# A three-layer block on one Trainium2 core: decay rates of the delta layer in column quarters right behind the scaled input, and the mixer's first slabs and input split inside the last head

### What is the reference?

```python
hx = modulate(rms_norm(x, norm_pre_mix[l]), sh1, sc1)      # h * (1 + scale) + shift; the context likewise
p = h @ w_in
f_in = p[..., OFF_F:OFF_Q]
beta = jax.nn.sigmoid(p[..., OFF_B:OFF_A])                 # 16 columns: 2 directions x 8 heads
a = p[..., OFF_A:OFF_G]                                    # 16 columns
g = -jnp.exp(a_log) * jax.nn.softplus(a + dt_bias)         # log decay rates
gates = jax.nn.sigmoid(p[..., OFF_G:])
o_f, s_f = chunk_gated_delta(q, k, v, g[:, :, 0], beta[:, :, 0], init_states[0])   # both directions
y_f = fourier_mix(f_in) @ w_fourier
y_d = o @ w_dn
return (gates[:, :, 0] * y_f + gates[:, :, 1] * y_d) @ w_out
```

### What does the change do?

It has two parts, one at each end of the delta block.

**At the start.** `w_beta_alpha` and `decay_rows` are loaded in `front()`, between the context and slab 1, at fixed places at the top of SBUF. Scaling `hT` moves out of `front()` to the top of the delta block's ACT and DVE lists, so the barrier comes before it. The decay products swap their sides: the 32 weight columns are stationary and 128 tokens of `h_fm` stream, x's four token groups in the four column quarters of bank 4, the context's two in two quarters of bank 5, with a wait for each scaled tile `k`. The results lie feature-major, so DVE copies them to `level_w` and PE turns them back into bank 0, behind the projection of q. The loads of `level_masks` and `diagonal` have a semaphore of their own (`e_lev`), waited for where the masks are used.

**At the end.** In the last head ACT makes the high part of `hT` (`h_high_early`, 8 casts of 128x512, two behind each of the first four `v_new` copies), and POOL the low part (8 subtractions). SP loads the mixer's slab 0 when the last projection is done and slab 1 after the last `ada_rows`; DVE splits both behind L1349. The mixer block then begins with none of this.

```diff
                         for j in range(4):
                             if j == 1:
                                 sp.dma_start(ct[:], d["ctx"][0].rearrange("(t p) n -> p t n", p=P)).then_inc(s_lc, 16)
+                                sp.dma_start(wba[:], win[:, :, OFF_B:OFF_G]).then_inc(e_ld, 16)
+                                sp.dma_start(rows[:, 0, :], d["a_log"].rearrange("a b c -> a (b c)").broadcast_to([P, 16])).then_inc(e_ld, 16)
+                                sp.dma_start(rows[:, 1, :], d["dt_bias"].rearrange("a b c -> a (b c)").broadcast_to([P, 16])).then_inc(e_ld, 16)
                             sp.dma_start(slabs[:, j], w_ada[:, 2 * j:2 * j + 2, 0:2048]).then_inc(s_w[j], 16)
...
-                        for e in range(2):
-                            dve.wait_ge(s_ev[e], 6)
-                        for k in range(KT):
-                            h = hT[:, k, 0:SEQ]
-                            nc.vector.tensor_scalar(h, h, wsc[:, 0, k:k + 1], shf[:, 0, k:k + 1], ALU.mult, ALU.add).then_inc(s_out, 1)
...
-                e_ld, e_mm, e_dv, e_ac = map(sem, "decay_loads decay_products decay_dve decay_act".split())
+                e_lev, e_sx, e_sc, e_wp, e_ws, e_mm, e_dv, e_ac = map(sem, (
+                    "level_masks_loaded x_scaled ctx_scaled decay_raw decay_raw_stored decay_products decay_dve decay_act").split())
+                hearly = nc.alloc_sbuf_tensor_at("h_high_early", [P, KT, SEQ], F32R, offset=place[cin.name] + 512)
+                hearly_low = rounded(hT)
+                d_hi, d_lo = sem("h_early_high"), sem("h_early_low")
...
-                        sp.dma_start(wba[:], win[:, :, OFF_B:OFF_G]).then_inc(e_ld, 16)
-                        sp.dma_start(rows[:, 0, :], d["a_log"].rearrange("a b c -> a (b c)").broadcast_to([P, 16])).then_inc(e_ld, 16)
-                        sp.dma_start(rows[:, 1, :], d["dt_bias"].rearrange("a b c -> a (b c)").broadcast_to([P, 16])).then_inc(e_ld, 16)
-                        sp.dma_start(lev[:], d["k_lev"]).then_inc(e_ld, 16)
-                        sp.dma_start(diag[:], d["k_diag"]).then_inc(e_ld, 16)
+                        sp.dma_start(lev[:], d["k_lev"]).then_inc(e_lev, 16)
+                        sp.dma_start(diag[:], d["k_diag"]).then_inc(e_lev, 16)
...
                         ada_slab(HD - 1, 1)
                         sp.wait_ge(ev["projected"].s, 5 * HD)
                         sp.sem_inc(ring.used[0], 4)
+                        ring.load_split(sp, 0)
+                        sp.wait_ge(s_ap, 2 * HD)
+                        ring.load_split(sp, 1)
...
-                        pe.wait_ge(e_ld, 80)
-                        for c in range(TT):
+                        pe.wait_ge(e_ld, 48)
+                        for b, c0, nt, ready in ((4, 0, TX, e_sx), (5, TX, TC, e_sc)):
                             for k in range(KT):
-                                last = nc.tensor.matmul(bank[0][:, 32 * c:32 * c + 32], hT[:, k, c * P:(c + 1) * P], wba[:, k, :],
-                                                        start=(k == 0), stop=(k == KT - 1))
-                        last.then_inc(e_mm, 1)
-                        pe.wait_ge(ring.ready[0], 16 * ring.n[0] + 64)
-                        for piece in ("q", "ctx", "k", "v", "z"):
+                                pe.wait_ge(ready, k + 1)
+                                for i in range(nt):
+                                    last = nc.tensor.matmul(bank[b][32 * i:32 * i + 32, 0:P], wba[:, k, :], hT[:, k, (c0 + i) * P:(c0 + i + 1) * P],
+                                                            start=(k == 0), stop=(k == KT - 1))
+                            last.then_inc(e_wp, 1)
+                        pe.wait_ge(ring.ready[0], 64)
+                        project("q", 0, 8)
+                        pe.wait_ge(e_ws, 2)
+                        nc.tensor.transpose(bank[0][:, 0:P], Ws[:, 0, :], ident)
+                        nc.tensor.transpose(bank[0][:, P:192], Ws[0:64, 1, :], ident[0:64, 0:64]).then_inc(e_mm, 1)
+                        for piece in ("ctx", "k", "v", "z"):
                             if piece == "v":
                                 ev["conv_in_filled"].wait(pe, 0, 3)
                             if piece == "z":
                                 ev["conv_in_filled"].wait(pe, 0, 4)
                             project(piece, 0, 8 * len(PIECES[piece]))
+                        pe.wait_ge(e_lev, 32)
                         pe.wait_ge(e_dv, 13)
...
+                                if not more and s < 4:
+                                    for k in (2 * s, 2 * s + 1):
+                                        nc.scalar.copy(hearly[:, k, :], hT[:, k, 0:SEQ]).then_inc(d_hi, 1)
...
+                        for k in range(KT):
+                            c = hT[:, k, SEQ:SEQ + CTX]
+                            nc.scalar.activation(c, c, ACT.Identity, scale=wsc[:, 1, k:k + 1], bias=shf[:, 1, k:k + 1]).then_inc(e_sc, 1)
...
+                            else:
+                                for k in range(KT):
+                                    pool.wait_ge(d_hi, k + 1)
+                                    nc.gpsimd.tensor_tensor(hearly_low[:, k, 0:SEQ], hT[:, k, 0:SEQ], hearly[:, k, :].bitcast(F32), ALU.subtract).then_inc(d_lo, 1)
...
+                        for k in range(KT):
+                            c = hT[:, k, 0:SEQ]
+                            nc.vector.tensor_scalar(c, c, wsc[:, 0, k:k + 1], shf[:, 0, k:k + 1], ALU.mult, ALU.add).then_inc(e_sx, 1)
                         nc.vector.memset(cin[:], 0.0).then_inc(s_pad, 1)
...
                         link = Link(dve, e_dv)
+                        dve.wait_ge(e_wp, 1)
+                        nc.vector.tensor_copy(Ws[:, 0, :], bank[4][:, 0:P]).then_inc(e_ws, 1)
+                        dve.wait_ge(e_wp, 2)
+                        nc.vector.tensor_copy(Ws[0:64, 1, :], bank[5][0:64, 0:P]).then_inc(e_ws, 1)
                         dve.wait_ge(e_mm, 1)
...
+                        dve.wait_ge(e_lev, 32)
                         with dve.Fori(0, HD - 1) as h:
                             turn(h, True)
                         turn(HD - 1, False)
                         dve.wait_ge(s_aa, 16)
                         nc.vector.tensor_tensor(gtrow[:, 0], gtrow[:, 0], gtrow[:, 1], ALU.mult).then_inc(s_af, 1)
+                        for q in range(2):
+                            ring.split(dve, q)
...
-                        for q in range(2):
-                            ring.load_split(sp, q)
                         sp.dma_start(dfc[:], d["k_dft_c"]).then_inc(m_ld, 16)
                         sp.dma_start(dft[:], d["k_dft_t"]).then_inc(m_ld, 16)
                         for q in range(2, len(plan_mix) + 2):
...
-                        h_ready = lambda m: pe.wait_ge(m_sh, 4) if m == 0 else None
+                        h_ready = lambda m: pe.wait_ge(d_lo, KT) if m == 0 else None
                         slab_products(pe, ring, 0, bank[0:4], *fm((hhr, hTr)), m_f, 4, before=h_ready)
...
-                        for half in range(2):
-                            ring.split(dve, half)
-                            c = slice(4 * half, 4 * half + 4)
-                            split_all(dve, m_sh, hhr[:, c, :], hT[:, c, 0:SEQ], hTr[:, c, 0:SEQ], 2 * half)
                         for half in range(2):
```

More of the change, by code:

```diff
@@ L332, in build @@
         cs32 = sb(delta, "c_silu", [P, KT, 32])
+        wba = nc.alloc_sbuf_tensor_at("w_beta_alpha", [P, KT, 32], F32, offset=SBUF_TOP - 1024)
+        rows = nc.alloc_sbuf_tensor_at("decay_rows", [P, 2, 16], F32, offset=SBUF_TOP - 1152)
+        e_ld = sem("decay_loads")
         PIECE_AT = (OFF_Q, OFF_K, OFF_V, OFF_Z)
@@ L423, in _ @@
                         act.wait_ge(s_rw, 1)
[L424 to L430 removed]
+                        nc.scalar.copy(mrow[:], bank[1][:]).then_inc(s_re, 1)
                         act.wait_ge(s_fold, 128)
@@ L490, in _ @@
                         for i in range(4):
-                            last = nc.tensor.transpose(bank[0][:, i * P:(i + 1) * P], rows[:, i * P:(i + 1) * P], ident)
+                            last = nc.tensor.transpose(bank[0][:, i * P:(i + 1) * P], mrow[:, i * P:(i + 1) * P], ident)
                         last.then_inc(s_rt, 1)
@@ L675, in first_mixer @@
                 VN = sb(ph, "v_new", [P, 2, 2, P])
-                wba = sb(ph, "w_beta_alpha", [P, KT, 32])
-                rows = sb(ph, "decay_rows", [P, 2, 16])
                 ada = ring.bufs[1][:, 0:2048]
@@ L1369, in first_mixer @@
                 fT = sb(ph, "fourier_in_fm", [P, 4, SEQ])
+                hh = sb(ph, "h_high", [P, KT, SEQ])
+                assert place[hh.name] == early
                 fa = sb(ph, "fourier_channels", [P, TX, 4, 2 * P])
```

30 lines of the change are left out of this document (13 added, 17 removed).

### What does the profiler show before the change?

The page is one execution under the profiler, slowest core; times in us unless marked ns, Lnnn a source line. Parts: engine busy times, 40 slices in busy tenths (PEclk is TensorE's granted clock), DMA queues, the critical chain, the costliest instruction groups (busy, mean ns, idle before and its releaser), DMA issues. The chain is left out here.

```text
span 2781.3 us, 37935 instructions
## 1 busy us (share of the span) xinstructions
PE 2423.2 (87%) x14782; PEld 1875.8 (67%) x14782; DVE 1389.9 (50%) x2365; ACT 880.2 (32%) x1975; POOL 524.4 (19%) x384
## 2 busy tenths in 40 slices
PE   5999999999975998679999579998669999999777
PEld 3555555555554676568888468886569989999535
DVE  2355655565554243479992233443344455554363
ACT  2223232233220100033331134554035565555110
POOL 0324332433230000014340000000001111111031
PEclk7999999999997999889999779999889999999768
DMA  6111111111002222223333202220122223222101
GB/s 239 53 32 38 53 60 31 37 53 53 15 16 80 76 88 90 61 61 104 93 94 103 73 25 71 62 60 2 55 64 61 65 67 85 75 69 77 38 24 61
DMA packets 221542, 178.34 MB, mean 64 GB/s; under 512 B 11876, under 2 KB 196947, under 8 KB 218223
## 3 DMA queue, kind: packets, MB, share of 16 engines
q1 hardware_dynamic: 220912, 176.32, 21.1%
q10 hardware_dynamic: 511, 0.37, 0.0%
HBM read 174.57 MB, written 2.10 MB: 64 GB/s over the span
## 5 line engine op out<-in xcount | busy, mean ns | idle before, releaser
L243 PE MATMUL bank<-dsw_slabs_r,dsw_h_high_r 128*128 128x384 f32 x1536 | 401.7, 342 | 14.9 <-DVE dsw_slabs_r L2417 11.8
L782 PE MATMUL bank<-h_fm,slab_ring 128*128 128x512 f32 (+1 forms) x768 | 315.3, 534 | 9.0 <-DVE inverse_t L1253 6.5
L243 PEld LDWEIGHTS bank<-dsw_slabs_r,dsw_h_high_r 128*128 128x128 f32 x1536 | 272.6, 189 | 24.3 <-DVE dsw_slabs_r L2417 12.1
L243 PE MATMUL bank<-dsw_slabs_r,dsw_h_fm_r 128*128 128x384 f32 x768 | 258.3, 336 | 0.0
L1672 DVE SCALAR_TENSOR_TENSOR ffn_gated_fm<-ffn_grid,ffn_conv_columns,ffn_gated_fm 128x512 f32<-128x512 f32 x176 | 194.7, 1106 | 14.5 <-ACT ffn_gated_fm L1642 9.1
L782 PEld LDWEIGHTS bank<-h_fm,slab_ring 128*128 128x128 f32 x768 | 131.8, 191 | 103.6 <-issue 91.4
L219 DVE CAST slab_ring_r<-slab_ring 128x2048 fp32r<-128x2048 f32 (+1 forms) x36 | 41.9, 1165 | 250.4 <-DMA slab_ring<-in_w_in 73.0
L243 PE MATMUL bank<-ffn_h_high_r,slab_ring_r 128*128 128x512 f32 x480 | 150.2, 392 | 8.6 <-PEq L538 8.6
L2417 DVE TENSOR_TENSOR dsw_slabs_r<-dsw_slabs,dsw_slabs_r 128x1536 fp32r<-128x1536 f32 x48 | 84.3, 1757 | 131.2 <-ACT dsw_slabs_r L2323 131.1
L243 PEld LDWEIGHTS bank<-dsw_slabs_r,dsw_h_fm_r 128*128 128x128 f32 x768 | 144.7, 188 | 0.0
L243 PE MATMUL bank<-fox_slabs_r,fox_h_high_r 128*128 128x384 f32 x512 | 134.5, 344 | 8.0 <-DVE fox_slabs_r L1976 8.0
(11 more groups left out here) (451 smaller groups left out, 5274.3 us busy)
## 6 DMA issues: line engine op xcount, KB each, us to landing
dsw_slabs<-in_dsw_w_in SPq DMA_DIRECT2D x144, 256.0 KB, 4.5
slab_ring<-in_w_in SPq DMA_DIRECT2D x52, 512.0 KB, 3.9
slab_ring<-in_w_ada SPq DMA_DIRECT2D x16, 1024.0 KB, 5.0
fox_slabs<-in_fox_w_in SPq DMA_DIRECT2D x64, 256.0 KB, 4.8
slab_ring<-in_w_up SPq DMA_DIRECT2D x30, 512.0 KB, 4.7
ada_slabs<-in_w_ada SPq DMA_DIRECT2D x4, 2048.0 KB, 22.4
ffn_third_slab<-in_w_up SPq DMA_DIRECT2D x14, 512.0 KB, 4.8
slab_ring<-in_w_down SPq DMA_DIRECT2D x14, 512.0 KB, 4.1
```

What stands on the lines that cost most here:

```text
L243: last = nc.tensor.matmul(o, w[i], a[j], start=start and n == 0, stop=stop and n == 2)
L782: last = nc.tensor.matmul(bank[bk][:, o:o + cols.stop - cols.start], w[:, j, k, :], hT[:, k, cols], start=(k == 0), stop=(k == KT - 1))
```

### How fast was the old version?

| | us |
|---|---|
| median of 3 runs (2784.84 to 2787.62) | 2785.7 |
| the profiled execution, its own time | 2783.08 |
| its span, first to last instruction | 2781.3 |
| PE busy in it | 2423.2 (87%) |
| DVE, ACT, POOL busy | 1389.9, 880.2, 524.4 |

### What happened to the run time?

Run time went down by 1.6%.

The changed kernel takes 2740.9 us (median of 4 runs, 2740.0 to 2743.7); the kernel before, beside it on the same chip, 2786.1 (2784.8 to 2787.6). The ratio is 0.984 with a 95% interval of 0.9825 to 0.9854, so 45.2 us less. 2744.4 was predicted, in a range of 2737 to 2753. Of the profiled executions the one after took 2740.91 by its own time and 2783.08 before it, 42.2 us less.

A forecast was written before the change was run, and what follows sets the result against it. PE, busy 87% of the time, was taken as the bound, with idle or slow stretches at both ends; first end 21.7 plus second end 19.6 gave 41.3 us off 2785.7, so 2744.4, range 2737 to 2753.

The forecast's parts named there:

- Loads in the slab queue: Front: the small loads ahead of three slabs delay slab 3's landing by 2.0 us, bounds 1.3 to 2.5.
- Barrier: First end: scaling starts 1.1 us after norm_scale is ready, at 43.7, and its eight tiles end at 47.4.
- Products: Decay products: x keeps pace with scaling, the context takes 3.3 us; q's projection starts at 51.1 instead of 73.25.
- Turns: First end: two turns between q and the context cost PE 0.4 us, bounds 0.2 and 0.9.
- Decay chain: Head 0: the log_decay chain behind q costs 0; as a rival it binds, 3 to 7 us, chance 0.05.
- ACT's casts and GpSimd: Last head: casts at most 1.5 us in 2.6 idle, eight subtractions 13.7 us, done by 838.1; both hidden.
- The mixer's start: Second end: PE begins 1.6 us behind the barrier's last copy, at 858.9 instead of 877.60, 18.7 us earlier.
- Clock at the mixer: Mixer's first products: 2.0 us more gained if the upper clock level holds; half, 1.0, was taken.
- the quarters do run side by side: Rival, decay products: quarters not side by side, 0.215 us a record as before, gain 28.0, 2757.7 us; chance 0.06.
- VectorE wasn't held up by GpSimd: Rival, last head: state updates wait for GpSimd's subtractions, head 6.8 us longer, 2751.2 us; chance 0.05.
- The mixer gave nothing back: Rival, mixer: a transfer not triggered by PE eats up to 19.6 us of lead, 2764.0 us; chance 0.06.
- The three loads in the queue: Rival, slab 3's landing: small pieces hold up the queue 49 us rather than 2, slower than before; chance 0.01.

The follow-up runs named there:

- wide_products: The changed kernel with the decay products in their old form, h as the stationary side, behind the whole scaling: median 2762.3 us.
- pe_late: The changed kernel with one VectorE memset ahead of the mixer's work, for which PE's first mixer product waits: median 2748.2 us.
- one_quarter: The changed kernel with all decay products, sides still swapped, in one column quarter, and six small copies instead of two: median 2748.5 us.
- h_in_mixer: The changed kernel with h's split back on DVE in the mixer's block, slabs still loaded and split early: median 2751.9 us.

### Why the prediction came out right

The mechanism was the one put as the forecast, and none of the rivals took part.

- **Loads in the slab queue**, 2.0 us: slab 3's product moved by 2.01, and the middle of seven profiles is that too, though one had 1.2 and one 4.6 over before's 34.69. The bounds (1.3 to 2.5) were too narrow.
- **Barrier**, 1.1 us: too long. DVE began scaling 0.53 us behind `norm_scale` (43.37 to 43.90). That the product on slab 3 took 3.64 us and the turns 1.11, at the lower clock, used up the difference, so that the time of 43.7 for the first tile was met to 0.2 by two errors against each other.
- **Products**: the pace of x's tiles was right (the last that waits for a tile is the one at 47.70). For the context, 32 records, 3.3 us at the lower level or 1.9 at the upper were offered and the lower one taken. From 47.70 on, the last tile's 8 records and the context's 32 took 2.8 together, where 0.4 and 3.3 had been put, as the level rose during them. q came at 50.53 instead of 51.1.
- **A clock term left out of the first end.** I costed q and what follows as unchanged. Before, the level was 0.50 until about 76, 3 us into q; now q starts at 1.00. From q's start to the products on `log_decay` it is 34.98 us in place of 35.83, though two turns were added: 1.25 us better. So the first end gave 23.6 at that point, with 21.7 predicted.
- **Turns**, 0.4 us: q ends and the context begins 57.50 to 57.90, 0.4.
- **Decay chain**, cost 0: it ended at 65.0 (66 forecast), the first convolution at 70.2 (70), and k's convolution was due at 72.6 rather than 74.5. The slack is 2.40 us, so 2.4 us more would have bound, and not the 4 that I gave it.
- **ACT's casts and GpSimd**, hidden: 1.14 us for two casts (at most 1.5 foreseen). A subtraction took 1.25 us, not 1.711, and all eight were done at 812.76, 19.9 us before the gate copies. The fastest of the 22 subtractions of the earlier trace rows took 1.30 us, so the form itself needn't cost 1.7; what slows the others, no run tells.
- **Slabs and gate copies**: the two splits ended on time, and of the 0.1 allowed for the copies nothing is seen.
- **The mixer's start**: 1.31 us behind the last gate-row copy rather than 1.6. The way from the last `ada_rows` to PE's first product got 19.06 us shorter; 18.7 - 0.1 = 18.6 was predicted.
- **Clock at the mixer**: half of 2.0 us was taken. It held: 44.2 - 42.3 = 1.9 us came here. The choice of half rested on a misreading. I took the 3.31 us of the product at 34.69 for the lower level's price behind 3.06 us of idleness. Windows of the kernel before, columns as in the earlier trace rows, show that PE came back at the upper level and that it fell some 0.4 us later, at 35.1:

```profile
34.00:35.00 1.00, 0.31 (x4) 0.16 (x8) 0.00 (x0) 0.00 (x0) 0.00 (x0) 1.00 1.16 296
35.00:36.00 1.00, 1.00 (x8) 0.22 (x4) 0.00 (x0) 0.00 (x0) 0.00 (x0) 0.54 1.16 289
```

All at the lower level, in the change, the same 16 records took 3.64 us, so the 52 ns of the sum for a record were too low as well (57); with 8 of them to a tile that is 0.45 us, still less than DVE's 0.47. The row left both cases open: at the mixer the level stayed up behind 2.64 us of idleness, in wide_products it fell with the second record behind 3.54, and half was luck as much as judgement. pe_late shows what the other case would have cost, 2.3.

Together the steps came to 41.3 us, and the trace shows 44.2 behind the mixer's first products; the 3 us between are the clock in the first end (1.2), the clock at the mixer (0.9), and some tenths each from q's earlier start and PE's quicker one. The medians (45.2) agree with that within their spread.

Of the **rivals**: the quarters do run side by side (by one_quarter 6.8 to 7.6 us would have been lost, and not the rival's 13.3, which held the price of 0.215 us a record for all 96). VectorE wasn't held up by GpSimd: 0.61 us for the state update with and without it, and the steps' spacing unchanged. The Trainium skill (SBUF — State Buffer, Who interferes with whom) has it so for operations with at most one input in SBUF, as the state update is, whose other tensor lies in PSUM, and the trace agrees. The mixer gave nothing back; the two ends alone and the whole add up. The three loads in the queue cost about 2 us, far from 49.

### What carries over to other kernels?

Where PE waits for a semaphore that covers several loads, see which of them it reads, and when each is issued: here 8 us went by for loads issued behind a barrier, some 3 of them for masks that were wanted much later. A product with few output columns wants them as the stationary side: then they can run side by side in the column quarters (5.9 us against 12.7 here, with the context's in only two of them). And a long stretch of busy PE isn't one at full clock by itself: look up its granted level, and try the other form of the product. Work that only a block's start needs (a split, the first slab) can go into idle engines of the stage before, and it pays twice if PE's idleness becomes so short that its clock holds.

### What was not expected of the hardware?

- The granted clock stayed at 0.50 for the 20.5 us of the decay products in their old form, with PE busy all the time, in all four profiles that have it; in their new form it rose during them in all seven, 2.7 to 4.9 us after their start.
- At the mixer the level held behind 2.64 us of idleness (five profiles), fell with the second record behind 3.54 (wide_products) and at about 5 us into a wait of 7.00 (pe_late). In the front of the kernel before it fell at 35.1, 0.4 us after PE had come back from 3.06 us of idleness, and in the change at 35.6, within a wait of 4.19.
- One unchanged stretch (1560 to 1660 us) took 3 us more in two profiles than in nine, with a lower granted clock, and another differed by 5: from the first product of `fox_scores` to the last, h_in_mixer took 249.1 us where the other kernels took 243.6 or 243.7 (granted clock 0.69 from 200 us behind that first product on, 0.89 in pe_late).
- GpSimd's subtraction of 128x512 took 1.25 us in the last head against 1.711 in the FFN of the kernel before.
